# Expert weights in four 4 MB places instead of eight 2 MB ones, with the gather per pair and the combine in one run

### What does this kernel compute?

```python
def moe(u, w_router, b_router, w_gate_up, b_gate_up, w_down, b_down):   # u: 264 x 1024
    logits = u @ w_router + b_router
    top_v, top_i = lax.top_k(logits, 4)
    gates = softmax(top_v)
    ...
    def expert_block(args):                       # the rows of one expert
        gu = xb @ w_gate_up[e] + b_gate_up[e]     # 1024 x 2048
        gate, up = gu[:, :1024], gu[:, 1024:]
        gate = minimum(gate, 7); up = clip(up, -7, 7)
        act = (up + 1) * (gate * sigmoid(1.702 * gate))
        return act @ w_down[e] + b_down[e]        # 1024 x 1024
    ...
    y = zeros.at[row_tok].add(yr * row_g[:, None])
```

### What does the change do?

Each expert's gate-and-up weights become two units of 4 MB and its down weights one. The units go round four places; each is loaded by two transfers of 2 MB, 16 KB for a partition, with a semaphore for each half. Tokens are gathered for one pair at a time (128 columns, the weights of the matmul contiguous), within the second expert's down matmuls. The first expert's down matmuls run before the second's. The eight combine matmuls follow each other in the next pair, over four banks. Gate and up columns, and the hidden values, are interleaved in another order to fit.

```diff
-WIDE = 2 * SLOT
-MSLOT = 8
+BIG = 4 * SLOT
+HALF = BIG // 2
+PLACES = 4
+UNITS = 6
...
-        wide = [ring[:, s * WIDE:(s + 1) * WIDE] for s in range(6)]
-        wide += [exn_t[:, 0:WIDE], pc_t[:, NPLAIN * NT - SLOT:NPLAIN * NT + SLOT]]
+        unit = [ring[:, BIG:2 * BIG], conv_t[:, 0:BIG], ring[:, 2 * BIG:3 * BIG], ring[:, 0:BIG]]
...
+            def unit_of(j, c):
+                if c < 4:
+                    return w_gu[2 * j + c // 2, 4 * P * (c % 2):4 * P * (c % 2) + 4 * P, :].rearrange("(p s) n -> p s n", s=4)
+                return w_dn[2 * j + c - 4, :, :].rearrange("(p s) n -> p s n", s=8)
+
+            def load_half(j, c, n, h):
+                rows = 2 if c < 4 else 4
+                sp.dma_start(unit[n % PLACES][:, HALF * h:HALF * h + HALF],
+                             unit_of(j, c)[:, rows * h:rows * h + rows, :].rearrange("p s n -> p (s n)")).then_inc((unit_landed, half_landed)[h][n % PLACES], 16)
...
-                        for chunk in (2, 3):
-                            load_chunk(0, chunk, chunk)
-                        load_half(7, 1)
-                        load_half(6, 0)
+                        load_unit(0, 0, 0)
+                        load_unit(0, 1, 1)
             sp.wait_ge(S["acc_ready"], 88)
-            for c in (4, 5):
-                load_chunk(0, c, c)
...
+            load_unit(0, 2, 2)
+            for h in range(2):
+                sp.wait_ge(S["acc_ready"], 92 + 4 * h)
+                load_half(0, 3, 3, h)
...
-            def gather(out, c):
-                for t in range(3):
-                    ins = gather_part(out[:, QUAD * (c % 2):QUAD * (c % 2) + QUAD], c, t)
...
+            def gather(bank, ks, ts=range(3)):
+                for t in ts:
+                    for k in ks:
+                        ins = mm(bank[:, P * (k % 4):P * (k % 4) + P], u_tok[0:ROWS[t], t, P * k:P * k + P],
+                                 pick[0:ROWS[t], t].rearrange("p w s -> p (w s)"), t == 0 and k % 4 == 0, t == 2 and k % 4 == 3)
...
-                    if not first:
-                        combine(i, 2 * kk)
-                        combine(i, 2 * kk + 1)
...
+                    if k == (6 if first else 3):
+                        pe.wait_ge(S["y_copied"], i + 1)
+                        pe.wait_ge(S["pgt_ready"], i + 1)
+                        for c in range(KT):
+                            combine(i, c)
...
-                if not final:
-                    pe.wait_ge(S["pick_ready"], g + 1)
-                    for c in range(3):
-                        gather(p_xt[c // 2], 4 * r + c)
+                if not (final and r):
                     pe.wait_ge(S["ht_ready"], 2 * i + 1)
+                    down(0, range(6))
                     turn_hidden(2 * i + 1)
-                    gather(p_xt[1], 4 * r + 3)
...
-                down(0)
-                ...
-                    down(1)
+                    down(0, range(6, KT))
+                    pe.wait_ge(S["ht_ready"], 2 * i + 2)
+                    down(1, range(4))
+                    pe.wait_ge(S["pick_ready"], i + 1)
+                    gather(p_xt[0], LEFT)
+                    gather(p_xt[1], RIGHT)
+                    down(1, range(4, KT))
```

More of the change, by code:

```diff
@@ L162, in build @@
         ys = small[:, 0:128].rearrange("p (t b) -> p t b", b=TS)
[L164 to L169, removed]
+        g1, u1, sg = (plain_t[:, GB * NT + 512 * i:GB * NT + 512 * i + 512] for i in range(3))
+        ht = exn_t[:, 0:1024].rearrange("p (w c s) -> p w c s", w=2, c=4)
+        n_final = exn_t[:, 1024:2048]
+        y_out = plain_t[:, GA * NT:GA * NT + D]
+        xt = [v.rearrange("p (k s) -> p k s", k=KT) for v in (plain_t[:, GA * NT + D:GA * NT + 2 * D], exn_t[:, 2048:3072])]
+        u_tok = plain_t[:, 0:3 * D].rearrange("p (t d) -> p t d", t=3)
         rows_out = u_tok
-        n_final = conv_t[:, 5 * D + PAIR + E + 2:6 * D + PAIR + E + 2]
-        squares = ring[:, 0:3 * D].rearrange("p (t d) -> p t d", t=3)
-        at = [6 * D + PAIR + E + 2]
+        squares = ring[:, 4 * SLOT:4 * SLOT + 3 * D].rearrange("p (t d) -> p t d", t=3)
+        at = [3 * D]
         def scratch(*shape):
@@ L178, in scratch @@
                 size *= n
-            v = conv_t[:, at[0]:at[0] + size]
+            v = plain_t[:, at[0]:at[0] + size]
             at[0] += size
-            assert at[0] <= NCONV * NT
+            assert at[0] <= GA * NT
             if len(shape) == 1:
@@ L271, in build @@
         bc_landed = [sem(f"bc_landed{i}") for i in range(2)]
-        w_landed = [sem(f"w_landed{i}") for i in range(MSLOT)]
-        p_comb = ps[6:8]
+        p_comb = [ps[6], ps[7], ps[4], ps[5]]
         p_u = [[ps[2], ps[6]], [ps[3], ps[7]], [ps[4], ps[0]]]
-        u_junk = [[plain_t[:, o:o + 512] for o in pair] for pair in ((512, 1536), (1024, 2048), (2560, 4608))]
+        u_junk = [[u_tok[:, t, 512 * h:512 * h + 512] for h in range(2)] for t in range(3)]
         p_logits, p_rank0, p_rank12, p_total = ps[5], ps[1], ps[2], ps[1]
-        p_first = [[ps[3], ps[4]], [ps[5], ps[6]], [ps[2], ps[2]], [ps[3], ps[3]]]
-        p_xt, p_y, p_ht, p_pg = ps[0:4], ps[4:6], ps[6], ps[7]
+        p_first, p_xt, p_y, p_ht, p_pg = ps[3:5], ps[0:2], ps[4:6], ps[6], ps[7]
         p_rows = [ps[0:2], ps[2:4], ps[6:8]]
@@ L281, in build @@
         landed = [sem(f"stream_landed{i}") for i in range(4)]
+        unit_landed = [sem(f"unit_landed{i}") for i in range(PLACES)]
+        half_landed = [sem(f"half_landed{i}") for i in range(PLACES)]
+        right_landed = [sem(f"right_landed{i}") for i in range(2)]
         dve_step, pool_step = sem("dve_step"), sem("pool_step")
@@ L382, in _ @@
[L382 to L402, removed]
-                if final:
-                    for x in range(2):
-                        load_down_half(j, x, 1)
@@ L407, in _, with load_pair @@
-            load_pair(0, 0, 0, first=MSLOT)
+            load_unit(0, 2, 2)
+            for h in range(2):
+                sp.wait_ge(S["acc_ready"], 92 + 4 * h)
+                load_half(0, 3, 3, h)
+            def load_pair(p, j, r, first=0, final=False):
+                for c in range(first, UNITS):
+                    n = UNITS * r + c
+                    used = 2 * UNITS * PAIRS * p + 2 * UNITS * j + 2 * (c - PLACES)
+                    for h in range(2):
+                        if h == 0 or not (final and c >= 4):
+                            sp.wait_ge(S["w_used"], used + 1 + h)
+                            load_half(j, c, n, h)
+                if final:
+                    for h in range(2):
+                        for c in (4, 5):
+                            n = UNITS * r + c
+                            sp.wait_ge(S["w_used"], 2 * UNITS * PAIRS * p + 2 * UNITS * j + 2 * (c - PLACES) + 2)
+                            load_columns(j, c, n, h, (half_landed[n % PLACES], right_landed[c - 4])[h])
@@ L419, in _ @@
                 with sp.Fori(1, n_passes) as p:
-                    with sp.Fori(0, PAIRS // ROUND - 1) as q:
+                    sp.wait_ge(S["w_used"], 2 * UNITS * PAIRS * p)
+                    for c in range(PLACES):
+                        load_unit(0, c, c)
+                    load_pair(p, 0, 0, first=4)
+                    load_pair(p, 1, 1)
+                    with sp.Fori(1, PAIRS // ROUND - 1) as q:
                         for r in range(ROUND):
-                            load_pair(PAIRS * p + ROUND * q + r, r, ROUND * q + r)
+                            load_pair(p, ROUND * q + r, r)
                     for r in range(ROUND):
-                        load_pair(PAIRS * p + PAIRS - ROUND + r, r, PAIRS - ROUND + r, final=r == ROUND - 1)
+                        load_pair(p, PAIRS - ROUND + r, r, final=r == ROUND - 1)
             for n_done, t in enumerate(LAST):
@@ L808, in _, with take_pair @@
             n_passes = act.value_load(passes[0:1, 0:1], min_val=1, max_val=MAXP)
[L810 to L813 removed]
+            def take_pair(p, j, r, final=False, first=False):
+                i = PAIRS * p + j
                 if first:
[L815 removed]
                     with act.If(p < 1):
@@ L824, in take_pair @@
                 squash(2 * i + 1)
+                take_hidden(2 * i + 1, 1)
                 if not (final and r):
-                    if not final:
-                        take_gathered(g, 1 - u, 2 * r)
-                    take_hidden(2 * i + 1, 1)
-                    if not final:
-                        take_gathered(g, 1 - u, 2 * r + 1)
-                    act.wait_ge(S["w_used"], CHUNKS * i + CHUNKS)
-                    for h in range(2):
-                        ins = nc.scalar.copy(y_out[:, 512 * h:512 * h + 512], p_y[h][:, :])
+                    for x in range(2):
+                        if x:
+                            take_right(i + 1, 1 - r, p_xt[1])
+                        act.wait_ge(S["w_used"], 2 * UNITS * i + 10 + 2 * x)
+                        for h in range(2):
```

(198 more changed lines are left out.)

221 lines of the change are left out of this document (77 added, 144 removed).

### Where does the old version spend its time?

How to read it: one execution, slowest core, us unless ns; L and a number is a source line. 1 busy time by engine, 2 the same in 40 slices (tenths; PEclk the granted TensorE clock), 3 DMA queues, 4 the chain that set the end, 5 groups by cost and what they waited for, 6 DMA issues and landing times.

```text
span 1413.4 us, 16428 instructions
## 1 busy us (share of the span) xinstructions
PE 1387.6 (98%) x6520; PEld 735.0 (52%) x6520; DVE 412.3 (29%) x1076; ACT 254.7 (18%) x561; POOL 35.8 (3%) x56
## 2 busy tenths in 40 slices
PE   9999999999999999999999999999999999999897
PEld 8888878888887443343333333334333333343233
DVE  3754465794322121121120211212112021121112
ACT  2113364384102210110100101001010010110002
POOL 1000012110000000000000000000000000000000
PEclk9999999999999999999999999999999999999999
DMA  9444548897975589999999999999999999999994
GB/s 244 148 148 124 175 136 241 277 363 225 299 242 218 211 332 429 428 427 428 428 429 427 428 427 427 428 428 429 427 428 427 427 428 428 428 428 428 426 426 182
DMA packets 105329, 488.63 MB, mean 346 GB/s; under 512 B 10051, under 2 KB 73755, under 8 KB 78583
## 3 DMA queue, kind: packets, MB, share of 16 engines
q1 hardware_dynamic: 96616, 460.47, 81.3%
q0 software_dynamic: 4608, 24.41, 4.9%
q10 hardware_dynamic: 4034, 2.72, 0.7%
HBM read 476.64 MB, written 11.19 MB: 345 GB/s over the span
## 4 chain that ended last, share of the span: by engine, by line
PE 88%; DMA 7%; ACT 2%; DVE 2%; issue 1%; ACTq 0%; POOL 0%; SPq 0%; POOLq 0%; DVEq 0%
PE bank L295 85%; PE bank L891 3%; DMA ring<-in_w_down 2%; DMA ring<-in_w_gate_up 2%; DMA plain_conv<-in_w_down 2%; ACT ring L684 0%; ACT plain_conv L609 0%; DVE ring L1515 0%; ACT ring L640 0%; DVE exn L1515 0%; ACT ring L635 0%; ACT ring L644 0%; ACT ring L633 0%; DVE plain_conv L1512 0%; DVE ring L1512 0%
## 5 line engine op out<-in xcount | busy, mean ns | idle before, releaser
L295 PE MATMUL bank<-ring,plain_conv 128*64 128x512 f32 x2304 | 520.6, 601 | 3.8 <-DMA ring<-in_w_down 3.1
L295 PEld LDWEIGHTS bank<-ring,plain_conv 128*64 128x64 f32 x2304 | 158.5, 138 | 324.3 <-issue 322.1
L295 PE MATMUL bank<-plain_conv 128*64 128x512 f32 (+5 forms) x1072 | 268.6, 526 | 4.8 <-issue 4.4
L295 PE MATMUL bank<-exn,ring 128*128 128x264 f32 (+1 forms) x1168 | 263.9, 387 | 2.8 <-ACT plain_conv L581 2.6
L295 PEld LDWEIGHTS bank<-exn,ring 128*128 128x128 f32 (+1 forms) x1168 | 219.3, 189 | 44.0 <-issue 5.0
L1729 DVE TENSOR_TENSOR xT<-xT,bank 128x264 f32<-128x264 f32 x128 | 55.0, 429 | 489.9 <-PE bank L295 488.9
L295 PEld LDWEIGHTS bank<-plain_conv 128*64 128x64 f32 (+3 forms) x1072 | 115.4, 159 | 100.5 <-issue 95.3
L295 PE MATMUL bank<-exn,plain_conv 128*64 128x512 f32 x384 | 114.7, 596 | 0.1
L787 ACT ACTIVATE plain_conv<-plain_conv 128x512 f32<-128x512 f32 x32 | 20.1, 629 | 381.9 <-DVE plain_conv L1734 381.9
L1734 DVE TENSOR_SCALAR plain_conv<-bank 128x512 f32<-128x512 f32 x32 | 22.0, 688 | 209.7 <-PE bank L295 209.7
L295 PE MATMUL bank<-ring 128*128 128x264 f32 (+3 forms) x520 | 80.4, 336 | 0.0
(11 more groups left out here) (275 smaller groups left out, 650.6 us busy)
## 6 DMA issues: line engine op xcount, KB each, us to landing
ring<-in_w_gate_up SPq DMA_DIRECT2D x96, 2048.0 KB, 22.6
ring<-in_w_down SPq DMA_DIRECT2D x48, 2048.0 KB, 24.8
ring<-in_w_in SPq DMA_DIRECT2D x36, 1024.0 KB, 5.4
exn<-in_w_gate_up SPq DMA_DIRECT2D x15, 2048.0 KB, 23.7
plain_conv<-in_w_gate_up SPq DMA_DIRECT2D x15, 2048.0 KB, 25.4
exn<-in_w_down SPq DMA_DIRECT2D x7, 2048.0 KB, 24.6
plain_conv<-in_w_down SPq DMA_DIRECT2D x7, 2048.0 KB, 24.9
ring<-in_w_proj_b SPq DMA_DIRECT2D x8, 1024.0 KB, 6.8
```

Source lines behind the costliest of these rows:

```text
L295: return nc.tensor.matmul(out, w, x, start=start, stop=stop)
```

### How fast was the old version?

| | before |
|---|---|
| median of 3 runs | 1418.81 us (1417.53 to 1420.3) |
| span of the profiled execution | 1413.4 us |
| TensorE busy | 1387.6 us, 98% |
| TensorE weight loads | 735.0 us, 52% |
| VectorE busy | 412.3 us, 29% |
| ScalarE busy | 254.7 us, 18% |
| weight transfers of 2 MB, issue to landing | 22.6 to 25.4 us (median of a group) |
| DMA over the span | 488.63 MB, mean 346 GB/s |
| DMA, 700 to 1300 us | 428 GB/s |

### What happened to the run time?

New time over old: 0.9953, so close to no change.

The changed kernel takes 1411.49 us (median of 6 runs, 1408.85 to 1416.29) against 1418.14 us of the kernel before (6 runs, 1417.53 to 1420.3): a ratio of 0.9953, with a 95% interval of 0.9938 to 0.9969. It is faster by 6.7 us, where 13 us slower was forecast.

The account below looks back on a forecast made before the run. TensorE was taken to set the pace, transfers close behind. A gather costing 14 to 20 us more, against 3 us of hidden weight waits and earlier release of first down weights, was put at 13 us added: 1432 us, between 1412 and 1446.

Parts of the forecast that it names:

- TensorE sets the pace, with the transfers close behind: Expert loop: a pair takes TensorE 59.5 us without gaps between matmuls, its 24 MiB of weights 58.8 us at 428 GB/s.
- A 128-column gather record costs about 160 to 168 ns: Gather within each pair: 48 such records replace 24 at 283 ns, adding 14 us over 16 pairs, or 20 us at 168 ns.
- A slower TensorE hides 3 us of weight waits: TensorE's waits for weights: 3 us of them vanish when TensorE slows, set against the costlier gather.
- The first expert frees its first down weights earlier: Down passes: first down weights freed before the second expert's hidden values are ready; set against the gather's cost, no size given.
- The other side named in the prediction: 128-column records at half of 283 ns, earlier releases closing first-pair transfer gaps: near 1410 us; faster by over 0.2% got 0.22.

### Why was the prediction wrong?

**The main cause.** The kernel ended 6.7 us earlier because the weight transfers no longer run dry in the first pair of experts. The first pair frees its places earlier: by the new order and the finer release, which the runs show, and by a shorter gather, which is read from the traces alone. From 530 to 1300 us the transfers run at 427 to 428 GB/s in both kernels, and the last weights land at 1396.3 us before and 1390.0 us after, 17.1 and 17.7 us ahead of the end. So what the stream misses before 530 us is missed at the end. The kernel before moved 23.43 MB from 470 to 540 us, the changed one 26.13 MB; the 2.70 MB more are 6.3 us at 427 GB/s, and the profiled spans differ by 5.7 us. The profiled executions follow this, but for the one with TensorE's work given back, which had no slack on TensorE (25.82 MB, 0.7 us less, and a span longer by 3.1 us):

| kernel | MB from 470 to 540 us | less than changed, in us at 427 GB/s | span longer than changed, us |
|---|---|---|---|
| changed | 26.13 | | |
| changed, first pair in the order of before | 25.69 | 1.0 | 1.2 |
| changed, other pairs in that order | 25.07 | 2.5 | 2.0 |
| before | 23.43 | 6.3 | 5.7 |
| changed, first pair in that order, and each down place freed only at the end of its pass | 23.07 | 7.2 | 7.3 |
| before, with less gather | 22.27 | 9.0 | 8.7 |
| changed, two transfers held back once | 18.84 | 17.1 | 17.2 |

In all seven the kernel ended 17.0 to 17.8 us after the last weights had landed. The count takes in when the first pair starts in that execution, which differs by a few us: in the last row the first reload, the first transfer into a place that this pair has freed, goes out 6.4 us later than in the changed kernel. From the first reload to the end, the kernel before took 8.1 us longer than the changed one (943.0 against 934.8 us), and the changed kernel with the old order in the first pair and its places freed at the end of a pass 3.5 us longer.

**"TensorE sets the pace, with the transfers close behind": the step that failed.** The prediction took 59.5 us for a pair, 2.2 us of loop turn among them, against 58.8 us for its weights at 428 GB/s. But the loop turns once in four pairs, so that a pair is 57.35 us and a quarter of the turn, 57.9 us: less than the transfers need. TensorE seldom waited because it was using up the places that had been filled before the experts began: in the kernel before, its first wait for weights in the expert loop came at 1326 us. Taking some 22 us of gather off the kernel before left it at 1417.83 us, ratio 0.9997 (0.9984 to 1.0010); giving the changed kernel some 12.5 us of TensorE's work back left it at 1412.04 us. TensorE's busy share of 98% was no evidence: 595 of 600 us were busy in a kernel that 22 us less work did not shorten. The Trainium skill says in "Perfetto Trace Analysis", section "Identifying the Most-Contended Engine", that the busy share of matmuls is not a good measure of how close TensorE is to its roofline; no run here measures that distance. The Trainium skill, in the same page, section "Roofline", puts the aggregate of a core's 16 DMA engines at about 435 GB/s on trn2; the 427 to 428 GB/s here, with a DMA share of 1.01, agree.

**"A 128-column gather record costs about 160 to 168 ns": mis-sized.** It was priced by a 128-column transposition and took 128 ns, 48 in 6.13 us. The transpositions taken for the price were the slower of two groups in the same pair; the next four took 0.58 us (801.22 to 801.80), 145 ns each:

```profile
801.80 1.67 PE L295 MATMUL bank<-plain_conv 128*128 128x256 f32 x6
803.40 7.09 PE L295 MATMUL bank<-ring,plain_conv 128*64 128x512 f32 x32
```

The gather is 0.6 us a pair shorter (6.7, in parts of 5.1 and 1.6, to 6.1), where 0.9 us longer was forecast, and the eight combine matmuls in one run take 3.8 instead of 4.4 us; with both, TensorE's pair became 1.5 us shorter. With the transfers setting the pace, this shows little in the time of the later pairs: the changed kernel took 1412.04 us with 0.9 us of work a pair given back.

**"A slower TensorE hides 3 us of weight waits": the other way round.** TensorE became quicker, and its matmuls' waits for down weights rose from 3.1 to 13.3 us.

**"The first expert frees its first down weights earlier": named, and given no value.** This is a good part of the gain. Before, the first pair gathered, turned the second expert's hidden values and ran both experts' down passes interleaved, and 14.3 us lay between the eighth and the ninth reload of a place; changed, 3.4 us. The old order alone, put back in the first pair, makes it 10.2 us, opens no gap and costs 1.3 us; with each down place released at the end of its pass besides, 13.6 us, it costs 4.7 us: 1416.19 us, ratio to before 0.9989 (0.9975 to 1.0002). So this part of the gain takes the new order and the finer release together. The old order in all other pairs but the last costs nothing (1411.04 us). Holding two transfers back once, with no instruction of the computing engines changed, costs 12.8 us.

**The other side named in the prediction**, a gather that costs nothing more and earlier releases that close the first pair's gaps, with an end near 1410 us, is close to what happened; faster by over 0.2% got 0.22.

**What stays open.** Of the 6.7 us, 4.7 came back with the old order and each down place of the first pair freed only at the end of its pass; the other 2 lie within the intervals. In the profiled executions, counted from the first reload, it is 3.5 of 8.1 us. The other 4.6 us go with the first eight reloads, which took 39.4 us before and 35.0 us in the changed kernel and all its variants; the first pair's gather, which falls into that stretch, took 6.8 us before and 3.1 us changed. That this shorter gather is worth the rest is argued, as no run put it back by itself. Nor is it shown that the gap alone, closed in the kernel before, would have paid in full: TensorE's matmuls there waited only 3.8 us for weights after 440 us, so that it could have paid about that much, by an estimate from these waits, and TensorE's shorter pairs would have been needed for the rest. Less work on TensorE alone paid nothing (1417.83 us).

### What carries over to other kernels?

Where a stream and an engine are both almost full, compare what each needs for one unit of work without waits and loop turns (57.35 against 58.8 us here); a full queue of places makes the engine look like the limit until it has used them up. Then look for windows in which the saturated resource moves nothing: here 5 us at 0 GB/s in the first pair were most of what there was to gain, and TensorE was busy through them. Release a buffer at the first moment it is done with where the lead is thinnest, here in the first pair; in the later pairs it was worth nothing (1411.04 against 1411.49 us).

### What did the runs show of the hardware that was not expected?

A float32 record with 128 weight columns took 128 ns with 128 columns moving (48 in a row, contiguous weights), less than half of the 283 ns with 256 columns (weights taken with a step of two), and less than the 145 to 168 ns of a transposition of the same size. The number of columns and the step were changed together, so the two are not told apart. The mean of a run of records is not what one of them is worth: with eight of a pair's 24 records of 256 columns left out, TensorE's pair was 1.7 us shorter, 215 ns a record, and with eight records of 128 columns more it was 0.9 us longer, 111 ns a record. Records of 264 columns took 235 ns in a run of sixteen (3.76 us) and 272 ns in runs of four (1.09 us).
